# Narrow projections in four column groups, with a new order of loads and tasks

### Which function is being tuned?

```python
def attn_project(h, w_in, q_g, k_g, pos):
    z = h @ w_in
    q, k, v = ...                # 8 query heads, 2 key and value heads of 128
    qi, ki, wi = ...             # index queries (8 x 64), index key (64), index weights (8)
    ...
def sparse_attend(q, qi, wi, q_pos, k, v, ki, k_sel):
    s = einsum('bqhd,bkd->bqhk', qi, ki) * IDX_DIM ** -0.5
    score = einsum('bqhk,bqh->bqk', relu(s), wi * N_IDX_HEADS ** -0.5)
    score = where(admissible, score, NEG_INF)
    _, idx = top_k(score, k_sel)
    ...                          # logits with the chosen keys, softmax, p @ chosen values
def gmlp_mixer(h, w_in, v_g, w_s, b_s, w_out):
    z = gelu(h @ w_in)
    u, v = z[..., :D_GM], rms_norm(z[..., D_GM:], v_g)
    ...                          # s = u * (masked w_s applied to v + b_s)
    return s @ w_out, v
```

### What does the change do?

The sample's values (v 4, 16 tokens) and the index weights (w, 8 columns) were eight accumulating matmuls each. Now chunk k of K goes to column group k mod 4, that is to 32 partitions of PSUM, so each group holds the partial sum of two chunks. ScalarE copies the four partial sums out, and one matmul with a matrix of stacked identities (`sum_groups`, made by VectorE from two tables) adds them up: tasks "vc" and "wc". The weight columns or tokens are taken 32 wide, so that the wanted ones stand last in a group.

Beside it: some keys of `ORDER` move (keys 3 and query 0 earlier, values later, "wt" behind "rqi 1"); the late tables load before two index-query units, and weight unit 10 (values) before unit 9 (the last two query heads), which goes behind the caches; item "x" comes before item "s", with other banks; exponentials are issued after the copies of the turned probabilities; late embeddings and the turning of rows change places; in layer 1 one row sum comes a block later, and transposes of v are interleaved with the matmuls of gu 6.

```diff
@@ -61,6 +61,7 @@
 VT = T0 - HALO - CH
 
 REPL, ROWS = 4, 32
+GROUPS = P // ROWS
 SHIFTS = [30] + list(range(28, -1, -2))
 STEPS = len(SHIFTS)
 LOW = SHIFTS.index(14)
...
@@ -117,14 +118,14 @@
 
 
 ORDER = [("ki", 0), ("norm", 0), ("rki", 0), ("k", 0), ("first", 0), ("spread", 0), ("qi", 0), ("qi", 1), ("w", 0), ("rqi", 0)]
-ORDER += [("qi", 2), ("qi", 3), ("wt", 0), ("rqi", 1), ("begin k", 1), ("old", 0), ("old", 1), ("rows", 0), ("oldscore", 0)]
+ORDER += [("qi", 2), ("qi", 3), ("wc", 0), ("rqi", 1), ("wt", 0), ("begin k", 1), ("old", 0), ("old", 1), ("rows", 0), ("oldscore", 0)]
 ORDER += [("score", 0), ("k", 1), ("begin k", 2), ("head", 0), ("head", 1), ("step", 0), ("head", 2), ("head", 3), ("k", 2)]
-ORDER += [("step", 1), ("head", 4), ("head", 5), ("so", 0), ("step", 2), ("head", 6), ("head", 7), ("k", 3), ("step", 3), ("rk", 0)]
-ORDER += [("q", 0), ("step", 4), ("sk", 0), ("rk", 1), ("q", 1), ("step", 5), ("q", 2), ("rq", 0), ("q", 3), ("step", 6)]
-ORDER += [("q", 4), ("bk", 0), ("rq", 1), ("step", 7), ("q", 5), ("bk", 1), ("q", 6), ("step", 8), ("rq", 2), ("q", 7), ("begin v", 0)]
-ORDER += [("step", 9), ("rq", 3), ("v", 0), ("begin v", 1), ("step", 10), ("sq", 0), ("v", 1), ("step", 11), ("begin v", 2)]
-ORDER += [("step", 12), ("logits", 0), ("v", 2), ("step", 13), ("begin v", 3), ("logits", 1), ("v", 3), ("step", 14)]
-ORDER += [("begin v", 4), ("v", 4), ("logits", 2)]
+ORDER += [("step", 1), ("head", 4), ("head", 5), ("so", 0), ("k", 3), ("step", 2), ("head", 6), ("head", 7), ("rk", 0), ("q", 0)]
+ORDER += [("step", 3), ("sk", 0), ("rk", 1), ("q", 1), ("step", 4), ("q", 2), ("rq", 0), ("step", 5), ("q", 3), ("step", 6)]
+ORDER += [("q", 4), ("rq", 1), ("bk", 0), ("step", 7), ("q", 5), ("bk", 1), ("q", 6), ("step", 8), ("rq", 2), ("q", 7), ("begin v", 0)]
+ORDER += [("step", 9), ("rq", 3), ("v", 0), ("step", 10), ("begin v", 1), ("v", 1), ("sq", 0), ("step", 11), ("begin v", 2)]
+ORDER += [("v", 2), ("step", 12), ("logits", 0), ("begin v", 3), ("step", 13), ("v", 3), ("logits", 1), ("v", 4)]
+ORDER += [("step", 14), ("logits", 2), ("vc", 0)]
 STEP_KINDS = ("norm", "first", "spread", "old", "rows", "oldscore", "score", "head", "step", "begin k", "begin v", "logits")
 TASKS = [(k, 2 if k[0] in ("ki", "rki", "rk", "bk", "sk", "sq") else 1) for k in ORDER if k[0] not in STEP_KINDS]
 K_STEP = 5
...
@@ -135,7 +136,7 @@
 TASK_UNITS |= {("q", h): ("q", h // 2) for h in range(H)}
 
 
-VALUE_BANKS = {("v", 0): 3, ("v", 1): 0, ("v", 2): 3, ("v", 3): 1, ("v", 4): 3}
+VALUE_BANKS = {("v", 0): 3, ("v", 1): 0, ("v", 2): 3, ("v", 3): 1, ("v", 4): 3, ("vc", 0): 3}
 
 
 def task_banks():
...
@@ -187,16 +188,16 @@
 
 
 
-ITEMS = [("h", h) for h in range(H)] + [("s", 0), ("x", 0)]
+ITEMS = [("h", h) for h in range(H)] + [("x", 0), ("s", 0)]
 NI = len(ITEMS)
 SAMPLE = ITEMS.index(("s", 0))
 _FREE = (2, 0, 1)
-SCORE_BANKS = [(_FREE[i % 3],) for i in range(H - 1)] + [(7,), (0, 1, 2), (7,)]
+SCORE_BANKS = [(_FREE[i % 3],) for i in range(H)] + [(7,), (0, 1, 2)]
 TURN_BANKS = [(3, 4, 5) if k == "s" else (4 - i % 2,) for i, (k, _) in enumerate(ITEMS)]
 LATE = (H - 2, H - 1)
 LATE_BANKS = {H - 2: 1, H - 1: 2}
 ROW_BANKS = {"s": 4, "x": 7}
-OUT_BANKS = [(6 - i % 2,) for i in range(H - 1)] + [(6,), (0,), (5,)]
+OUT_BANKS = [(6 - i % 2,) for i in range(H - 1)] + [(6,), (7,), (0,)]
 
 
 def before(banks, i):
...
@@ -593,24 +597,24 @@
             for u in (2, 3):
                 load(u)
             load_ropes(rope_qi, rope_qi_in, DI, s_rope_qi)
+            sp.dma_start(tables[:, 3 * P:], tables_in[:, 3 * P:]).then_inc(s_tables_late, 16)
             for u in (4, 5):
                 load(u)
             sp.dma_start(kidx_b[:, 0:PAST], kidx_in).then_inc(s_kidx, 16)
-            sp.dma_start(tables[:, 3 * P:], tables_in[:, 3 * P:]).then_inc(s_tables_late, 16)
             for dst, src in ((mask_s, mask_s_in), (hot, hot_in), (steps, steps_in)):
                 sp.dma_start(dst[:, :], src).then_inc(s_masks, 16)
             load_ropes(rope_q, rope_q_in, P, s_ropes)
             load_ropes(rope_k, rope_k_in, P, s_ropes)
             sp.dma_start(mask_m[:, :], mask_m_in).then_inc(s_mask_m, 16)
-            for u in (6, 7, 8, 9):
+            for u in (6, 7, 8, 10):
                 load(u)
             sp.dma_start(key_b[:, :, 0:PAST], key_in).then_inc(s_cache, 16)
             sp.dma_start(val_b[:, 0:8, :], val_in).then_inc(s_cache, 16)
             for l, src in enumerate((p0_in, p1_in)):
                 sp.dma_start(emb[l][:, :, :], src).then_inc(s_emb, 16)
-            load(10)
             sp.dma_start(convw[:, :, :, :], convw_in).then_inc(s_conv_w, 16)
             sp.dma_start(past[:, :, :, :], past_in).then_inc(s_conv_w, 16)
+            load(9)
             first_gate = UNIT["gv", 0]
             for u in range(11, len(UNITS)):
                 load(u)
...
@@ -640,6 +644,12 @@
                     pe.wait_ge(s_w[u % LOADS], 16 * (u // LOADS + 1))
                 return unit(u)
 
+            def group_part(k, b, few, moving):
+
+                g = k % GROUPS
+                return pe.matmul(psum[ROWS * g:ROWS * g + ROWS, b, 0:moving.shape[-1]], few, moving,
+                                 start=(k < GROUPS), stop=(k >= KC - GROUPS), skip_group_check=True)
+
             def project(key):
 
                 kind, i = key
...
@@ -657,8 +667,17 @@
                                          start=(k == 0), stop=(k == KC - 1))
                 elif kind == "w":
                     for k in range(KC):
-                        last = pe.matmul(psum[0:HI, b, 0:T0], w[:, k, P:P + HI], xg[:, k, :],
-                                         start=(k == 0), stop=(k == KC - 1))
+                        last = group_part(k, b, w[:, k, P + HI - ROWS:P + HI], xg[:, k, :])
+                elif kind == "wc":
+                    pe.wait_ge(made_sums, 1)
+                    pe.wait_ge(taken, n_taken["w", 0])
+                    last = pe.matmul(psum[0:HI, b, 0:T0], sum_groups[:, TQ - HI:TQ], w_parts, start=True, stop=True)
+                elif key == ("v", 4):
+                    for k in range(KC):
+                        last = group_part(k, b, xk[:, k, TK - ROWS:TK], w[:, k, :])
+                elif kind == "vc":
+                    pe.wait_ge(taken, n_taken["v", 4])
+                    last = pe.matmul(psum[0:TQ, b, 0:G * P], sum_groups[:, :], v_parts[:, :], start=True, stop=True)
                 elif kind == "ki":
                     for k in range(KC):
                         pe.wait_ge(*((op_k_odd, n_op_k_odd[k]) if k % 2 else (op_k_even, n_op_k_even[k])))
...
@@ -671,9 +690,8 @@
                         last = pe.matmul(psum[:, b, 0:HALF], w[:, k, P * g:P * g + P],
                                          xk[:, k, HALF * a:HALF * a + HALF], start=(k == 0), stop=(k == KC - 1))
                 elif kind == "v":
-                    m = P if i < TP // P else TQ
                     for k in range(KC // 2 if ("begin v", i) in ORDER else 0, KC):
-                        last = pe.matmul(psum[0:m, b, 0:G * P], xk[:, k, P * i:P * i + m], w[:, k, :],
+                        last = pe.matmul(psum[:, b, 0:G * P], xk[:, k, P * i:P * i + P], w[:, k, :],
                                          start=(k == 0), stop=(k == KC - 1))
                 elif kind == "rqi":
                     pe.wait_ge(s_tables, 16)
...
@@ -739,12 +757,12 @@
 
             def begin_values(i):
 
-                key, m = ("v", i), P if i < TP // P else TQ
+                key = ("v", i)
                 if TASK_BEFORE[key] is not None:
                     pe.wait_ge(taken, n_taken[TASK_BEFORE[key]])
                 w = weight(UNIT[TASK_UNITS[key]])
                 for k in range(KC // 2):
-                    pe.matmul(psum[0:m, TASK_BANK[key], 0:G * P], xk[:, k, P * i:P * i + m], w[:, k, :],
+                    pe.matmul(psum[:, TASK_BANK[key], 0:G * P], xk[:, k, P * i:P * i + P], w[:, k, :],
                               start=(k == 0), stop=False)
 
             def search_step(i):
...
@@ -828,8 +846,6 @@
                 pe.wait_ge(pt_taken, n_pt_taken[i])
                 if before(OUT_BANKS, i) is not None:
                     pe.wait_ge(out_taken, n_out_taken[before(OUT_BANKS, i)])
-                if i > SAMPLE:
-                    pe.wait_ge(pt_taken, n_pt_taken[SAMPLE])
                 out = weighed(i)
                 tiles = chunks(keys_of(i), P)
                 if kind == "h":
...
@@ -924,12 +940,13 @@
                     search_step(STEPS - 1)
                 if i + 3 < NI:
                     scores(i + 3)
+                if i == NI:
+                    embed(LATE[0]).then_inc(late_proj, 1)
                 if i:
                     weigh(i - 1)
-            embed(LATE[0]).then_inc(late_proj, 1)
-            turn_rows("s")
             turn_rows("x")
             embed(LATE[1]).then_inc(late_proj, 1)
+            turn_rows("s")
 
 
             def dense(key, w_of, x_of, width, ready=None):
...
@@ -956,7 +973,7 @@
```

(60 more changed lines are left out.)

### Where does the old version spend its time?

The page is one execution under the profiler, slowest core; times in us unless marked ns, Lnnn a source line. Parts: engine busy times, 40 slices in busy tenths (PEclk is TensorE's granted clock), DMA queues, the critical chain, the costliest instruction groups (busy, mean ns, idle before and its releaser), DMA issues.

```text
span 497.6 us, 9995 instructions; the slowest of 8 cores (493.0 to 497.6 us)
## 1 busy us (share of the span) xinstructions
PE 481.1 (97%) x3835; PEld 449.4 (90%) x3835; DVE 236.3 (47%) x832; ACT 169.1 (34%) x479; POOL 94.1 (19%) x295
## 2 busy tenths in 40 slices
PE   7999899799989999999999999999999999999997
PEld 7795599676679999999999999999899999999997
DVE  0734899796732245555552003533424555561004
ACT  2522435223452332222331115564344333331222
POOL 3030056501000322222220001340021222120000
PEclk9999999999999999999999999999999999999999
DMA  8992008943004988788878758999589999999971
GB/s 207 321 312 95 0 2 259 306 198 126 3 1 156 307 274 272 260 253 261 261 233 283 253 178 275 279 348 313 190 264 314 308 321 313 326 290 310 332 258 50
DMA packets 20534, 115.88 MB, mean 233 GB/s; under 512 B 3956, under 2 KB 4836, under 8 KB 9606
## 3 DMA queue, kind: packets, MB, share of 16 engines
q1 hardware_dynamic: 19846, 113.74, 70.8%
q0 software_dynamic: 496, 1.46, 0.7%
q10 hardware_dynamic: 144, 0.03, 0.0%
HBM read 113.42 MB, written 1.81 MB: 232 GB/s over the span
## 4 chain that ended last, share of the span: by engine, by line
PE 85%; DVE 6%; DMA 5%; ACT 1%; SPq 1%; issue 1%; POOL 0%; ACTq 0%; DVEq 0%; POOLq 0%
PE psum L946 29%; PE psum L968 11%; PE psum L1075 11%; PE psum L969 10%; DMA ring<-in_weights 3%; PE psum L1059 3%; PE psum L1060 2%; PE psum L656 2%; DMA xk<-in_xk 2%; PE psum L671 2%; DVE bias_s L1477 1%; PE psum L666 1%; PE psum L817 1%; PE psum L747 1%; PE psum L778 1%; PE psum L676 1%
## 5 line engine op out<-in xcount | busy, mean ns | idle before, releaser
L946 PE MATMUL psum<-xg,ring 128*128 128x148 f32 (+1 forms) x832 | 105.6, 289 | 0.0
L946 PEld LDWEIGHTS psum<-xg,ring 128*128 128x128 f32 x832 | 104.8, 190 | 0.4 <-ACT xg L1266 0.3
L968 PE MATMUL psum<-ring,xg 128*84 128x128 f32 x416 | 79.9, 274 | 0.0
L969 PE MATMUL psum<-xg,ring 128*128 128x84 f32 x416 | 72.8, 256 | 0.0
L969 PEld LDWEIGHTS psum<-xg,ring 128*128 128x128 f32 x416 | 62.8, 191 | 0.0
L1075 PE MATMUL psum<-hidden,ring 128*128 128x146 f32 (+1 forms) x440 | 54.1, 285 | 0.0
L1075 PEld LDWEIGHTS psum<-hidden,ring 128*128 128x128 f32 x440 | 53.9, 190 | 0.0
L1721 DVE TENSOR_TENSOR conv_in<-psum,inv 128x132 f32<-128x132 f32 (+1 forms) x88 | 22.8, 259 | 61.2 <-PE psum L946 32.9
L1345 ACT ACTIVATE silu<-conv 128x148 f32<-128x148 f32 (+1 forms) x44 | 13.2, 300 | 106.5 <-DVE conv L1731 106.5
L968 PEld LDWEIGHTS psum<-ring,xg 128*84 128x84 f32 x416 | 48.0, 155 | 0.0
L1880 POOL COPY conv_in<-past 128x2 f32<-128x2 f32 x88 | 18.0, 205 | 127.1 <-DVE conv_in L1722 127.0
(11 more groups left out here) (326 smaller groups left out, 783.1 us busy)
## 6 DMA issues: line engine op xcount, KB each, us to landing
ring<-in_weights SPq DMA_DIRECT2D x84, 1024.0 KB, 7.0
ring<-in_weights SPq DMA_DIRECT2D x16, 896.0 KB, 6.1
xk<-in_xk SPq DMA_DIRECT2D x4, 528.0 KB, 11.6
ring<-in_weights SPq DMA_DIRECT2D x4, 512.0 KB, 14.0
key_b<-in_key SPq DMA_DIRECT2D x1, 1024.0 KB, 10.6
val_b<-in_val SPq DMA_DIRECT2D x1, 1024.0 KB, 13.1
x<-in_x SPq DMA_DIRECT2D x2, 296.0 KB, 12.8
ring<-in_weights SPq DMA_DIRECT2D x1, 544.0 KB, 10.0
```

The costliest lines, as they stand in the source:

```text
L946: last = pe.matmul(bank(key, width), w_of[k], x_of(k), start=(k == 0), stop=(k == n - 1))
L968: rows = pe.matmul(token_bank(odd), x_of(k), w[:, k, P:2 * P], start=(k == 0), stop=(k == KC - 1))
L969: last = pe.matmul(bank(even, tokens(even)), w[:, k, 0:P], x_of(k), start=(k == 0), stop=(k == KC - 1))
```

### How long did it take before?

| | |
|---|---|
| time, median of 3 runs | 497.47 us (497.39 to 500.36) |
| the profiled execution's own time | 499.38 us |
| its span, slowest core (all cores: 493.0 to 497.6) | 497.6 us |
| TensorE matmuls (PE) busy | 481.1 us, 97% |
| TensorE weight loads (PEld) busy | 449.4 us, 90% |
| VectorE (DVE) busy | 236.3 us, 47% |
| ScalarE (ACT) busy | 169.1 us, 34% |
| GpSimd (POOL) busy | 94.1 us, 19% |
| DMA, mean | 233 GB/s |
| chain that ended last | PE 85%, DVE 6%, DMA 5% |

### Faster or slower?

Run time went down by 1.0%.

| | before | after |
|---|---|---|
| time, median of 4 runs each | 497.97 us (497.39 to 500.36) | 493.5 us (492.99 to 494.4) |
| ratio, with its 95% interval | | 0.9895 (0.9871 to 0.992) |
| span of the slowest core in the profiled execution | 497.6 us | 491.7 us |
| spans of all cores in it | 493.0 to 497.6 us | 489.8 to 491.7 us |
| busy TensorE | 481.1 us | 479.1 us |

What follows compares the result with a forecast made beforehand. TensorE, VectorE and weight loads were taken to bound the kernel in turn until about 155 us, with TensorE hardly waiting after. Terms 0.8 + 2.3 + 2.8 + 1.4 + 1.0 = 8.3 us gave 489.2 us, range 485.5 to 493.8.

Steps and rivals of the forecast that it cites:

- The way to the other side: Strongest contrary case: both sums come on top, late index weights hold VectorE up, search gives nothing back: 499.3 us; no separate chance.
- the groups taking turns: Contrary case, both projections: four column groups run one after another, not side by side, so both sums add 0.75 us.
- the search bound by VectorE: Contrary case, search: VectorE sets the time there, so the earlier key and query projections give nothing back.
- Index weights in groups and the order around them, 0.8 us: Index-weight matmuls in four column groups save 1.2 us, but VectorE gets them later and turns both query halves: 0.8 remain.
- The sample's values in groups, 2.3 us: Half of the last value projection, 16 wide, in four column groups: saves 2.3 us on the path to the logits.
- The wait for the value weights, 2.4 us: Loading value weights ahead of the last query weights, which must wait for ring space, removes a 2.4 us wait.
- shorter waits for the search's comparisons, 2.8 us together: Earlier key and query projections take about half of 2.3 us of comparison waits; with the value-weight wait, 2.8 us counted.
- The attention tail, 1.4 us: Sample item last, so other work covers its softmax: 2 us gained, less 0.6 us for its rows turned last.
- Layer 1, 1.0 us: In layer 1 the 0.8 us wait for copies of v and part of that for the row sums go: 1.0 us.

### Why was the prediction right in direction, and where it was off?

The forecast was 489.2 us, 8.3 us less, in a range of 485.5 to 493.8 us; the measured 493.5 us lies at the range's upper edge, with 4.5 us less. The direction came out, of the size about half, and that with one term of the wrong sign: that the time still fell into the range owes something to luck. The main cause of the measured outcome: the sample's values in four column groups give 2.1 us, and loading the value weights ahead of the last query weights gives about 2 us on the slowest core, while the new order of the search takes 1.6 us back. The way to the other side was summed to 499.3 us; its terms, 0.75 and 1 us on 497.47, give 499.2. Of them the groups taking turns didn't come true, and the search bound by VectorE did. Point by point:

- *Index weights in groups and the order around them, 0.8 us.* Measured 0.69 us: the first index score comes 20.99 us behind the sums of squares, where it came at 21.68. With both projections put back to eight full matmuls each 0.48 us of it were lost. The other 0.2 us are left to the order of rotations and loads around them, which no run takes apart.
- *The sample's values in groups, 2.3 us.* Measured 2.13 us: with the projections put back the way from the first logits to the dense blocks took 46.23 us, with groups 44.10. The prediction had taken the overlap of two column groups from another place of the kernel (36 passes in 2.19 us, 0.06 us each) and carried it over to four; it held, with 16 passes of the sample's values in 1.07 us.
- *The wait for the value weights, 2.4 us, and shorter waits for the search's comparisons, 2.8 us together.* This is the step that failed. The part on the load order was right in kind: alone, it made the way from the first index score to the first logits 62.28 us on every core, where it had been 62.66 to 66.80, and the median span of a core at full clock fell from 494.3 to 492.65 us. But the 2.4 us were those of one core; others had waited between 0 and 2.9 us, and what the slowest core gains is about 2 us. The part on the search had the wrong sign. With the old order put back in the changed kernel that way was 62.63 us instead of 64.27. The prediction looked at the waits of TensorE for VectorE (2.3 us in all) and took them for time to be won by giving TensorE work. The limit is VectorE: from about 70 to 100 us it is busy for 4.82 to 4.93 of each 5 us (cores 2 and 7). What counts is how soon it gets the sums for its next count, and the new order put more matmuls in front of three of those steps: 2.90 us of idle VectorE there, 0.91 with the old order. With query head 4 moved into the longest wait of TensorE, that wait of 2.1 us went away and the way to the first logits stayed at 64.27 us on the two cores at full clock.
- *The attention tail, 1.4 us.* Measured 0.53 us. The covered softmax was sized about right (2.0 us of waits), but a new wait of 0.9 us for ScalarE's copy, which the prediction didn't have, took nearly half. On ScalarE the copy of the last-but-one head's result, for which TensorE waits, now stands behind the sample's exponential of 1.24 us (changed kernel, core 3, where TensorE goes on at 140.39 us):

```profile
138.74 1.24 ACT L1209 ACTIVATE probs<-psum,stat,q_inv 128x1040 f32<-128x1040 f32 x1
139.85 0.23 ACT L1209 ACTIVATION_READ_ACCUMULATOR probs<-psum,stat,q_inv 128x1 f32 x1
139.94 0.30 ACT L1279 ACTIVATE attended<-psum 128x128 f32<-128x128 f32 x1
```

- *Layer 1, 1.0 us.* Measured 0.5 us, from 343.6 to 343.1 us behind the first dense block. The two waits for the copies of v, 0.8 us, became one of 1.0 us, so that part of the prediction missed. What was won is the row sum, one block later: before, TensorE waited 0.36 us for it, and the first matmul of the gu blocks, the next projection, came 182.44 us behind the first dense block where it now comes at 181.86. That is 0.6 us, ahead of anything to do with v. This is read from the two traces alone and no run takes it apart.

Added up: 0.69 + 2.13 + 2 - 1.64 + 0.53 + 0.5 = 4.2 us of the 4.5 measured. The later place of the value projections, for which the prediction had no term, adds another 0.1 us by the stages. The rest is not assigned; the load order's share on the slowest core is an estimate from core spans and no better than half a us.

The granted clock was to stay full and did not quite; it had not been full before either, as the prediction read it on one core only. Behind the wait for the value weights it fell on two of the other cores, to 0.78 and 0.83 over 5 us. In the changed kernel, behind the 2.1 us wait of TensorE, it fell on four cores, for a few us, from 2.4 to 1.2 GHz. The windows of the changed kernel on core 7 and on core 2 (us, busy time and count of TensorE matmuls, TensorE loads, VectorE, ScalarE and GpSimd, then granted clock, DMA share, GB/s):

```profile
75.00:80.00 5.00, 3.40 (x24) 2.96 (x25) 4.93 (x15) 2.23 (x8) 0.00 (x0) 1.00 0.78 224
```

```profile
75.00:80.00 5.00, 3.91 (x18) 3.92 (x19) 4.93 (x14) 1.56 (x5) 0.00 (x0) 0.66 0.89 272
```

Behind that wait eight matmuls took 3.92 us on core 2 that took 2.25 on core 7. VectorE did as much on both, 4.93 us, and so the way to the first logits is 64.44 us on core 2 and 64.26 on core 7: where VectorE sets the time, the slower TensorE costs 0.2 us.

### What carries over to other kernels?

Where two engines take turns at the limit, look for the one that has no idle time behind the wait: work moved ahead of a step that this engine waits for costs, even when it fills idle time of the other. A projection with few columns or few tokens can be spread over four column groups, each with a part of K, and summed by one small matmul; here it gave 2.1 us where the next thing waited for stood behind the projection and not behind its sum, and 0.5 us where VectorE waited for the sum itself. In a queue that issues in order, a load that must wait for space goes behind all those that needn't: here that took away a wait of 0 to 2.9 us by core. Such a wait has to be read on all cores, since the slowest sets the time.

### What did the runs show of the hardware?

- Four column groups of 32, with 32-bit operands and K of 128, ran 16 passes of 148 columns in 0.71 us and 16 of 256 columns in 1.07 us, 0.044 and 0.067 us a pass, where single passes took 0.136 and 0.227.
- Idle times of the same length left the clock at 2.4 GHz on some cores and took it to 1.2 GHz on others in the same execution: behind 2.1 us of idle TensorE it fell on four of eight cores, in or behind 3.2 us on six of eight. In the kernel before, 2.2 and 2.9 us of waiting for weights took it down on two cores, and 2.4 us on a third did not. The Trainium skill, "TensorE: Matmul & The Clock Gate", section "What's actually happening", has the two levels, and the rows agree: 16 passes of 148 columns in 3.92 us on one core and 2.24 on another.
- On the two chips of the experiments, most executions of every kernel, the one before included, had a lower clock in the dense blocks: the stretch behind the first dense block took 354 to 371 us instead of 343, at mean clocks of 0.97 to 0.94 over the span. Where it took 371 us, with the new load order alone, the granted clock was 0.81 from 200 to 300 us on cores of both dies and 1.00 from 350 us on. The stretch from the first logits to the dense blocks kept its time to 0.1 us. On one of the chips the clock was low early as well, 0.81 from 20 to 30 us on most cores of one die, and the way to the first index score took 23.3 to 24.2 us there instead of 21.0 to 21.7. The lower clock did not always take a whole die: in one execution cores 2 and 3 took 491.9 and 494.1 us at full clock, and cores 0 and 1 of the same die 520.2 and 518.9 us at 0.94. Single executions went much lower: 808.04 us at clocks of 0.56 to 0.75. Why the chips granted less was not tried.
